# Prompt rows over eight cores instead of seven, the sample put in core 0's last tile, table loads and key products moved

## The diff under test

The prompt is shared by eight cores with 133 query columns each; core 0 has the first 93 prompt rows, and the 32 sample rows in its last tile, with its own modulation columns, its own running sums of decays and masks that part the two (all cores run those operations). The attention masks, the rotary rows and the rotated keys are loaded at key tiles 5 to 7 instead of behind the last key tile. The square sums, decays and products of the keys stand one chunk earlier; the products are multiplied by a scalar per tile on VectorE in 8 operations, where GpSimd multiplied the decays before. ScalarE squares the keys, where GpSimd did. The first part of the inverse stands after chunk 14.

```diff
-NPROMPT = 7
...
-TQ = 148
+TQ = 133
...
-CACHE_T = 5
+CACHE_T, CACHED = 5, 2
 SAMPLE_LO = T - DEC
 STATE_LO = SAMPLE_LO - (CONV - 1)
+FIRST_N = SEQ - TQ * (NCORES - 1)
+FIRST_LO = STATE_LO - FIRST_N
...
-    extra = {0: [("lt", 6), ("dec", 0)], 1: [("lt", 7), ("gc", 0)], 2: [("gt", 0)], 5: [("ss", 0)], 6: [("sx", 0)]}
-    extra[9] = [("ss", 1)]
-    extra[10] = [("sx", 1)]
+    extra = {0: [("lt", 6), ("dec", 0)], 1: [("lt", 7), ("gc", 0)], 2: [("gt", 0)], 4: [("ss", 0)], 5: [("sx", 0)]}
+    extra[8] = [("ss", 1)]
+    extra[9] = [("sx", 1)]
     for h in range(H):
-        extra.setdefault(6 + h, []).append(("df", h))
-        extra.setdefault(7 + h, []).insert(0, ("kk", h))
+        extra.setdefault(5 + h, []).append(("df", h))
+        extra.setdefault(6 + h, []).insert(0, ("kk", h))
+    extra[14] = [("xl", 0), ("inv", 0)]
...
-    extra = {7: [("inv", 0)], 9: [("inv", 1)], 10: [("inv", 2)], 11: [("qs", 0)], 12: [("inv", 3)], 13: [("qk", 0)], 14: [("qk", 1), ("inv", 4)],
+    extra = {9: [("inv", 1)], 10: [("inv", 2)], 11: [("qs", 0)], 12: [("inv", 3)], 13: [("qk", 0)], 14: [("qk", 1), ("inv", 4)],
...
+PROMPT, SAMPLE = 1, 2
+
+
+def stream(core):
+
+    end = SEQ - TQ * (NCORES - 1 - core)
+    slot = np.arange(T)
+    pos = slot - T + end
+    if core == 0:
+        pos = np.where((slot >= FIRST_LO) & (slot < STATE_LO), slot - FIRST_LO, -1)
+    new = pos >= 0
     rest = -end % CHUNK
     pos[:rest] = end + np.arange(rest)
-    return pos, T - end
+    kind = PROMPT * (pos >= 0)
+    if core == 0:
+        cached, sample = slice(CACHE_T * P, CACHE_T * P + PAST), slice(SAMPLE_LO, T)
+        pos[cached], pos[sample] = np.arange(PAST), PAST + np.arange(DEC)
+        kind[cached] = kind[sample] = SAMPLE
+        new[sample] = True
+    return pos, kind, new
...
+def last_tile_parts(core):
+
+    i = np.arange(P)
+    part = (i >= SAMPLE_LO - (T - P)) * (core == 0)
+    last = part == part[-1]
+    return part, last
+
+
+def part_constants(core):
+    i, j = np.indices((P, P))
+    part, last = last_tile_parts(core)
+    same = part[:, None] == part[None, :]
+    columns_out = np.tile(np.where(last, 0.0, NEG)[None, :], (P, 1))
+    parts = [same & (i <= j), np.tile(last[:, None], (1, P)), np.where(same & (i <= j), 0.0, NEG), columns_out]
+    return np.ascontiguousarray(np.concatenate(parts, axis=1), dtype=np.float32)
...
-def attention_masks(pos):
-    keys = pos >= 0
-    q = pos[T - QW:]
-    seen = keys[None, :] & (np.maximum(pos, 0)[None, :] // CHUNK <= q[:, None] // CHUNK)
-    seen |= q[:, None] < 0
+def attention_masks(pos, kind, new):
+    chunk = np.maximum(pos, 0) // CHUNK
+    q, asks = slice(T - QW, T), (kind * new)[T - QW:]
+    seen = (kind[None, :] == asks[:, None]) & (chunk[None, :] <= chunk[q][:, None])
+    seen |= asks[:, None] == 0
...
-            if u >= H + 4:
-                sp_key_products(sp, u - H - 4)
+            if u >= H + 3:
+                sp_key_products(sp, u - H - 3)
             sp.dma_start(raw[u], w_in[:, :, D + P * u:D + P * u + P]).then_inc(s_raw[u % N_RAW], 16)
-        sp_key_products(sp, 4)
-        sp_key_products(sp, 5)
+        for h in range(5, H):
+            sp_key_products(sp, h)
         for i, (name, width, parts) in enumerate(Q_UNITS):
-            if i in (1, 2):
-                sp_key_products(sp, 5 + i)
...
-        for t in range(4, NT + 3):
-            sp_latent(sp, t)
-        sp.wait_ge(s_kT, NT)
-        sp.dma_start(blk_rot, a["late_constants"][:, 0:2 * P]).then_inc(s_late, 16)
-        sp.dma_start(late, a["late_constants"][:, 2 * P:NEXT]).then_inc(s_late, 16)
-        for n in range(2):
-            sp.dma_start(masks[n], a["attention_masks"][n]).then_inc(s_msk, 16)
-        sp.dma_start(krT, scr["krT"]).then_inc(s_msk, 16)
-        for t in range(NT + 3, 2 * NT):
+        for t in range(4, 2 * NT):
+            if t == 5:
+                sp.wait_ge(s_on, 2)
+                sp.dma_start(masks[0], a["attention_masks"][0]).then_inc(s_msk, 16)
+            if t == 6:
+                sp.dma_start(masks[1], a["attention_masks"][1]).then_inc(s_msk, 16)
+            if t == 7:
+                sp.dma_start(krT, scr["krT"]).then_inc(s_msk, 16)
+                sp.dma_start(late, a["late_constants"][:, 2 * P:NEXT]).then_inc(s_late, 16)
+            if t == NT + 3:
+                sp.wait_ge(s_kp, NT)
+                sp.dma_start(blk_rot, a["late_constants"][:, 0:2 * P]).then_inc(s_late, 16)
...
+            pe.wait_ge(s_ps, 16)
+            for b, every, own in ((0, cst[:, K_INC:K_INC + P], part_sums[:, 0:P]), (1, ones, part_sums[:, P:2 * P])):
+                cols = out[:, 512 * b:512 * b + TH]
+                pe.matmul(cols, every, wide(g_rate), start=True, stop=True)
+                x = pe.matmul(cols.rearrange("p (h t) -> p h t", t=NT)[:, :, NT - 1], own, g_rate[:, :, NT - 1], start=True, stop=True)
...
-                    act.activation(xT[:, k, lo:hi], xT[:, k, lo:hi], ACT.Identity, scale=G[:, k:k + 1], bias=mod[:, k:k + 1]).then_inc(s_u, 1)
+                    for own, a0, a1 in ((0, lo, min(hi, SAMPLE_LO)), (1, SAMPLE_LO, hi)):
+                        if a1 > a0:
+                            x = act.activation(xT[:, k, a0:a1], xT[:, k, a0:a1], ACT.Identity, scale=G[:, k, own:own + 1], bias=mod[:, 0, k, own:own + 1])
+                    x.then_inc(s_u, 1)
...
+        if u < H:
+            act.drain()
+            act.activation(ksqr[:, u], kc[:, u], ACT.Square).then_inc(s_ksq, 1)
...
-                dve.wait_ge(s_eb, t + 1)
+                dve.wait_ge(s_exp, t + 1)
+            if kind == "qk":
+                dve.wait_ge(s_eb, H)
...
-            dve.tensor_tensor(b, b, g_beta[:, heads], ALU.mult)
+            dve.scalar_tensor_tensor(b, b, -1.0, g_beta[:, heads], ALU.mult, ALU.mult)
             dve.drain()
-            dve.tensor_tensor(g_eb[:, heads], b, g_edl[:, heads], ALU.mult)
+            dve.scalar_tensor_tensor(g_eb[:, heads], b, -1.0, g_edl[:, heads], ALU.mult, ALU.mult)
...
-            dve.tensor_copy(gq[:, t, QA:TQ], E[:, t % 2, NT - 1])
+            if t == 0:
+                dve.wait_ge(s_pm7, 16)
+            dve.tensor_tensor(gq[:, t, QA:TQ], E[:, t % 2, NT - 1], part_masks[:, P:2 * P], ALU.add)
             dve.drain()
             for i in range(NT):
-                x = dve.scalar_tensor_tensor(E[:, t % 2, i], E[:, t % 2, i], g_cum[:, t, i:i + 1], cst[:, K_LOW:K_LOW + P], ALU.subtract, ALU.add)
+                low = cst[:, K_LOW:K_LOW + P] if i < NT - 1 else part_masks[:, 0:P]
+                x = dve.scalar_tensor_tensor(E[:, t % 2, i], E[:, t % 2, i], g_cum[:, t, i:i + 1], low, ALU.subtract, ALU.add)
             x.then_inc(s_sub, 1)
         if kind == "kk":
             if t >= 2:
                 dve.wait_ge(s_nls[t % 2], 16 * N_PIECES * (t // 2))
-            dve.scalar_tensor_tensor(OUT[:, t % 2], side8(job), -1.0, E[:, t % 2], ALU.mult, ALU.mult).then_inc(read_by(job), 2)
+            for i in range(NT):
+                x = dve.scalar_tensor_tensor(OUT[:, t % 2, i], side8(job)[:, i], g_b[:, t, i:i + 1], E[:, t % 2, i], ALU.mult, ALU.mult)
+            x.then_inc(read_by(job), 2)
...
-                dve.scalar_tensor_tensor(yt[:, j], src, gate[:, j:j + 1], xq[:, j], ALU.mult, ALU.add).then_inc(s_or, 1)
+                for own, cols in enumerate((slice(0, TQ - DEC), slice(TQ - DEC, TQ))):
+                    x = dve.scalar_tensor_tensor(yt[:, j, cols], src[:, cols], gate[:, j, own:own + 1], xq[:, j, cols], ALU.mult, ALU.add)
+                x.then_inc(s_or, 1)
...
+            pool.dma_start(part_masks, a["part_constants"][:, 2 * P:4 * P]).then_inc(s_pm7, 16)
...
-            pool.tensor_tensor(E[:, t % 2], E[:, t % 2], g_b[:, t].unsqueeze(2).to_broadcast([P, NT, P]), ALU.mult)
-            pool.drain()
-            pool.tensor_copy(ATA[:, t], E[:, t % 2, NT - 2, A_LO:P])
-            pool.tensor_copy(ATB[:, t], E[:, t % 2, NT - 1]).then_inc(s_eb, 1)
+            pool.tensor_scalar(ATA[:, t], E[:, t % 2, NT - 2, A_LO:P], g_b[:, t, NT - 2:NT - 1], None, ALU.mult)
+            pool.tensor_scalar(ATB[:, t], E[:, t % 2, NT - 1], g_b[:, t, NT - 1:NT], None, ALU.mult).then_inc(s_eb, 1)
...
-        if kind == "C" and 1 <= t <= H:
-            pool.wait_ge(s_silu, t)
-            pool.tensor_tensor(ksqr[:, t - 1], kc[:, t - 1], kc[:, t - 1], ALU.mult).then_inc(s_ksq, 1)
-        if kind == "Cend":
+        if kind == "xl":
             for i in range(2):
                 pool.wait_ge(s_nls[i], 16 * N_PIECES * (H // 2))
             pool.dma_start(wide(Xt.rearrange("p s j i -> p s (j i)")), scr["diag"].rearrange("b t h s j i -> (b t h) (s j i)")).then_inc(s_xl, 16)
+        if kind == "Cend":
```

More of the change, by code:

```diff
@@ L73 @@
 K_ID, K_ONE, K_INC, K_LOW, K_SEL = 0, P, 2 * P, 3 * P, 4 * P
-NCST = 4 * P + 1
+NCST = 4 * P + 2
 X_BLK, X_ROT, X_COS = 0, P, 2 * P
@@ L78 @@
 NCOL = 132
-TAB_LO = [0, 132, 204, 220, 284, 300, 321]
-NTAB = 577
+TAB_LO = [0, 132, 204, 220, 284, 300, 324, 333]
+NTAB = 589
```

(104 more changed lines are left out.)

3 lines of the change are left out of this document (2 added, 1 removed).

## The program it belongs to

```python
def _layer(x, c, pos, conv_buf, s0, past_ckv, past_kr, p):
    shift, scale, gate = jnp.split(c @ p['w_ada'] + p['b_ada'], 3, axis=-1)
    h = _rms(x, p['norm_gain']) * (1 + scale[:, None, :]) + shift[:, None, :]
    (qkv_raw, z_a, beta_raw, alpha_raw, q_raw, ckv_raw, kr_raw, z_b, g_a, g_b) = _split_in(h @ p['w_in'])
    o_a, conv_new, s_new = _deltanet(qkv_raw, beta_raw, alpha_raw, conv_buf, s0, p)
    o_b, ckv_new, kr_new = _mla(q_raw, ckv_raw, kr_raw, pos, past_ckv, past_kr, p)
    u_a, u_b = o_a * jax.nn.silu(z_a), o_b * jax.nn.silu(z_b)
    merged = jax.nn.sigmoid(g_a) * (u_a @ p['w_o_dn']) + jax.nn.sigmoid(g_b) * (u_b @ p['w_o_mla'])
    return x + gate[:, None, :] * (merged @ p['w_out']), conv_new, s_new, ckv_new, kr_new
# _deltanet: causal convolution of width 4 and silu over q, k, v; keys and queries normalised;
# in chunks of 64: L = tril(k k^T * beta * decay), inv(I + L), then a scan over the chunks that
# carries the state S of each of 8 heads.
# _mla: keys and values from a latent of 512, 8 heads of 128 + 64 (rotary), softmax over the keys
# of the query's own chunk and the chunks before it.
# _layer runs once for the prompt (c_prompt, zero state) and once for the sample (c_sample, cached state).
```

## Where the time went without the edit

| | |
|---|---|
| median of 3 runs | 790.77 us (789.51 to 791.64) |
| the profiled execution | 792.8 us, span 791.0 us (core 4; the cores lie between 778.8 and 791.0) |
| TensorE busy | 726.6 us, 92% |
| VectorE busy | 445.6 us, 56% |
| ScalarE busy | 267.8 us, 34% |
| GpSimd busy | 115.2 us, 15% |
| DMA | 95.52 MB, 121 GB/s on the mean |
| query and gate chunks, 128x148 (L773) | 832 matmul records, 113.8 us busy |
| output chunks, 128x148 (L1087) | 384 matmul records, 49.7 us busy |
| key and value chunks, 128x512 (L750) | 768 matmuls, 177.9 us busy |
| one 128x128 scalar_tensor_tensor of VectorE that reads PSUM (L1678) | 344 ns |
| one 128x1024 tensor_scalar of VectorE that reads PSUM (L1483, most of its group) | 980 ns |
| one weight unit of 1 MB (w_in), issue to landing | 7.8 us |

### Its profile

How to read it: one execution, slowest core, us unless ns; L and a number is a source line. 1 busy time by engine, 2 the same in 40 slices (tenths; PEclk the granted TensorE clock), 3 DMA queues, 4 the chain that set the end, 5 groups by cost and what they waited for, 6 DMA issues and landing times.

```text
span 791.0 us, 13656 instructions; the slowest of 8 cores (778.8 to 791.0 us)
## 1 busy us (share of the span) xinstructions
PE 726.6 (92%) x5307; PEld 615.4 (78%) x5307; DVE 445.6 (56%) x1043; ACT 267.8 (34%) x445; POOL 115.2 (15%) x117
## 2 busy tenths in 40 slices
PE   3479899999999999899879999999899879999998
PEld 0158898787888888899879999997677657366998
DVE  0634776756787986788731135555886603566221
ACT  4156334522345252113412234345444314333100
POOL 0155112312042121041000000001111011000000
PEclk9999999999999999999989999999999989999999
DMA  8992323222344364867785451116601421500285
GB/s 245 288 279 75 83 66 106 73 54 48 84 94 103 88 135 88 240 192 198 218 222 142 127 106 56 54 56 186 185 31 41 92 82 41 138 1 1 90 249 171
DMA packets 113120, 95.52 MB, mean 121 GB/s; under 512 B 29424, under 2 KB 105456, under 8 KB 112800
## 3 DMA queue, kind: packets, MB, share of 16 engines
q1 hardware_dynamic: 110368, 85.12, 39.8%
q0 software_dynamic: 2688, 9.54, 4.2%
HBM read 87.61 MB, written 7.03 MB: 120 GB/s over the span
## 4 chain that ended last, share of the span: by engine, by line
PE 71%; DVE 9%; DMA 8%; SPq 4%; ACT 3%; issue 3%; DVEq 2%; POOL 0%; ACTq 0%
PE PS L750 19%; PE PS L773 12%; PE PS L949 6%; PE PS L1087 4%; PE PS L737 3%; DMA region<-in_w_in 3%; DMA region<-in_w_out 2%; PE PS L721 2%; PE PS L890 2%; PE PS L886 2%; SPq L624 2%; PE PS L813 2%; PE PS L1050 2%; PE PS L1022 2%; DMA region<-in_w_ada 2%
## 5 line engine op out<-in xcount | busy, mean ns | idle before, releaser
L750 PE MATMUL PS<-region,region 128*128 128x512 f32 x768 | 177.9, 391 | 0.6 <-DVE region L1478 0.6
L750 PEld LDWEIGHTS PS<-region,region 128*128 128x128 f32 x768 | 143.1, 188 | 31.9 <-issue 1.7
L773 PE MATMUL PS<-Hq,region 128*128 128x148 f32 (+1 forms) x832 | 113.8, 296 | 5.6 <-DMA region<-in_w_in 3.7
L773 PEld LDWEIGHTS PS<-Hq,region 128*128 128x128 f32 x832 | 109.4, 194 | 7.1 <-DMA region<-in_w_in 4.5
L949 PE MATMUL PS<-region,region 128*128 128x512 f32 x384 | 95.0, 402 | 11.7 <-POOL region L1941 6.6
L949 PEld LDWEIGHTS PS<-region,region 128*128 128x128 f32 x384 | 72.2, 192 | 30.8 <-POOL region L1941 7.0
L1487 DVE SCALAR_TENSOR_TENSOR region<-PS,tab,region 128x148 f32<-128x148 f32 (+3 forms) x72 | 70.4, 978 | 5.5 <-issue 0.2
L1941 POOL TENSOR_TENSOR region<-region,region 128x512 fp32r<-128x512 f32 x16 | 22.1, 1386 | 228.9 <-ACT region L1351 228.9
L1087 PE MATMUL PS<-region,region 128*128 128x148 f32 x384 | 49.7, 290 | 0.5 <-DMA region<-in_w_out 0.3
L1087 PEld LDWEIGHTS PS<-region,region 128*128 128x128 f32 x384 | 48.6, 190 | 1.2 <-DMA region<-in_w_out 0.8
L737 PE MATMUL PS<-region,region 128*128 128x296 f32 x240 | 35.4, 308 | 1.2 <-ACTq L1144 1.2
(11 more groups left out here) (304 smaller groups left out, 1112.8 us busy)
## 6 DMA issues: line engine op xcount, KB each, us to landing
region<-in_w_in SPq DMA_DIRECT2D x20, 1024.0 KB, 7.8
region<-in_w_in SPq DMA_DIRECT2D x24, 512.0 KB, 5.2
region<-in_w_ada SPq DMA_DIRECT2D x16, 512.0 KB, 8.9
region<-in_x SPq DMA_DIRECT2D x8, 512.0 KB, 11.7
region<-scratch_gcum POOLq DMA_DIRECT2D x8, 512.0 KB, 5.8
region<-in_w_ada SPq DMA_DIRECT2D x4, 1024.0 KB, 5.6
region<-scratch_latT SPq DMA_DIRECT2D x16, 256.0 KB, 3.6
region<-in_w_o_dn SPq DMA_DIRECT2D x4, 1024.0 KB, 9.2
```

The lines of the kernel that those rows point to most:

```text
L750: last = pe.matmul(PS[:, 2 * (u % 2) + b], w[u % 2][:, k], x[:, k, 512 * b:512 * b + 512], start=(k == 0 and first), stop=(k == KD - 1 and ...
L773: x = pe.matmul(PS[:, n % 4, 0:HQ - lo], w[:, k, P * half:P * half + P], Hq[:, k, lo:HQ], start=(k == 0), stop=(k == KD - 1))
```

## Timing with the edit

The edit saved 1.3% of the run time.

The kernel after takes 780.97 us (median of 4 runs, lowest 779.35) against 790.75 us: a ratio of 0.9869, 95% interval 0.9849 to 0.9888, so 9.8 us faster. In some executions two or more cores are granted only 0.93 to 0.95 of the clock and the kernel takes longer (one of the four here, and the profiled executions of `inv_late` and `tables_late` further down), so that of those two kernels only the waits are used and, for `inv_late`, the cores at 0.978 or more.

The account below looks back on a forecast made before the run. The prediction took TensorE to set the pace nearly everywhere, its waits differing by stage. It summed -8 -2 -4 -1.5 +3 = -12.5 us, giving 778.3 us; it predicted 778 us, range 770 to 787.

Parts of the forecast that it names:

- the costs of the rest: Outside the inverse columns: +1 us for eight key multiplications per head, +1 us for small pieces at the start.
- Tables loaded earlier: Value products: spreading tables over key tiles removes most of a 6.6 us wait and 2.5 us behind it; -8 us.
- Narrower chunks: Query and output chunks: 133 of 148 columns, about 0.2 us less per chunk; counted -2, -4 and -1.5 us.
- The first 26 query chunks: Query chunks up to about 410 us: DMA at 0.92, so they soon wait for weights; -2 us.
- the last 26 query chunks: The 26 query chunks around the state recurrence: DMA to spare; -4 us.
- the output: Output chunks at the end: a weight unit lands in 8.46 us, about two units of TensorE work; -1.5 us.
- First inverse columns ahead of the last convolution: Last value chunk: the first inverse columns stand ahead of its convolution; +1 us.
- VectorE in the convolution chunks: Key products: eight 344 ns multiplications per head replace one of about 1 us, bringing VectorE close to full; +1 us.
- the start: Start of the kernel: small pieces; +1 us.
- the strongest way to a slower kernel: Convolution chunks: VectorE, waiting in order for products, stores and the inverse's load, becomes the bound; over 16 us, 794 us.

Follow-up runs that it names:

- inv_late: The kernel after with the first inverse columns back at query chunk 7, their load staying after chunk 14: 787.22 us, ratio 0.9939.
- tables_late: The kernel after with masks, rotary rows and rotated keys loaded behind the last key tile and the wait for all transposed keys: 799.94 us.

## Review

### Why the time came out near the prediction, and what the prediction had wrong

**The main cause.** Two gains and one loss make the measured 9.8 us. With 133 columns in place of 148 and nothing else (the first 93 prompt rows left out) the kernel before took 781.23 us in place of 790.75 (ratio 0.9871). With the earlier tables as well it took 773.36 us (0.9777). The whole change took 780.97 us (0.9869), because it puts the first columns of the inverse ahead of the last convolution on VectorE: with those columns moved one convolution later and nothing else it took 772.62 us (0.9774). That is 0.7 us from the two gains alone, so the rest of the change costs nothing that these runs can tell. I predicted 778 us, within a range of 770 to 787, and the time came out near it partly by luck. I had put the columns of the inverse about 7 us too low, and the narrow chunks and the costs of the rest 2 us each on the other side.

**Tables loaded earlier: right.** I said that SyncE held the last latent tiles behind 1 MB of masks, that a hole of 6.6 us and a stretch at low clock would go, and counted 8 us. Adding the early tables to the narrow chunks took 7.9 us off (781.23 to 773.36). With the tables late again, and the inverse columns out of the convolution's way, the kernel took 779.73 us, against 772.62 with both early tables and the columns out of the way: 7.1 us. From the first key product to the first score the median core took 6.0 us less with the early tables in both pairs (125.1 to 119.1, and 128.3 to 122.3). Between 625 and 645 us TensorE was busy for 13.43 us at a granted clock of 0.83 before and for 20.00 us at 1.00 after. Another 3 us of that stage (122.3 against 119.1) come from another part of the change that no run isolates.

The clock in that stretch was a mix of full clock and half, 2.4 and 1.2 GHz. The Trainium skill, "TensorE: Matmul & The Clock Gate", Part 1, lists these two as the states to be seen, and beside them a third at 13/16 of the clock. The traces here agree: the clock records of the kernels before and after hold 1.0 and 0.5 alone, and those of two kernels hold 0.81 too: the one with only the first inverse columns put back at query chunk 7, for 149 us on two cores, and the one with only the tables put back, for 144 to 161 us on all eight. The half-clock stretch that followed the hole before is absent after.

**Narrower chunks: right in the mechanism, undersized.** I took 0.2 us off a chunk, and the chain shows 1.82 us where it showed 2.02. Of the 15 us that this makes I counted 7.5, because weight loads would take the rest. With the columns alone the kernel gained 9.5 us (790.75 to 781.23), 7.2 of it in the query stage of the median core and 2.5 in the output. The first 26 query chunks, where I had seen the DMA at 0.92 of its time, gained 0.4 us (66.7 to 66.3) where I had counted 2. There nearly all of it was lost: waits for weights rose from 3.7 to 5.9 us in the slowest cores, and what took the rest no run parts. The terms that were too small are those of the later chunks: the last 26 query chunks gained 5.7 us (169.3 to 163.6) where I had counted 4, and the output 2.5 where I had counted 1.5.

**First inverse columns ahead of the last convolution: the step that failed.** I counted +1 us. In the order walked by VectorE the columns stand between the convolutions of chunks 14 and 15, and open with a wait for blocks that GpSimd asks for at 307.7 us. On the slowest core VectorE stood 7.33 us. For the first 5.2 us of that chunk 15's matmuls had not ended, so the convolution could not have begun; for the last 2.1 it was held by the load. Then came 4.2 us of columns, and the convolution started at 323.0 us instead of 317.2. TensorE's third query chunk, which needs that chunk's PSUM banks, waited 8.4 us instead of 1.7, and from 316 to 329 us the granted clock was 0.78. On all eight cores the columns took 4.2 us and the load added 0 to 2.1, and TensorE waited 6.4 to 8.4 us. So the +1 was below the columns' own work, which delays the convolution one for one, and left no room for the load. The load is 1 MB and took 11.0 us, with four weight loads of 1 MB issued by SyncE within 16 us from 304.8 us on and the DMA at 0.79 of its time between 316 and 329 us. In the kernel before the same load took 12.1 us and nobody waited for it, since the first columns stood at query chunk 7. That the weight loads are what makes it slow is an argument from the trace; no run took them away.

The price in the kernel's time, about 8 us, is larger than what the query stage shows on the median core (233.2 against 229.7 us). It lies in the slowest cores. On the three cores where the load added 2 us the query stage took 235.3 to 238.2 us, against 225.2 to 232.8 with the columns one convolution later. On the other five, although TensorE waited 2 to 5 us more for the convolution there too, it took 227.2 to 232.7 against 227.1 to 232.0, and only one of them lost more than 1 us. Those three cores were granted 0.83 to 0.87 of the clock between 380 and 420 us, and the five 0.91 to 1.00; the cores of the kernel with the columns later had 0.88 to 0.96. This is one execution of each, and no run parts the load from the columns, so how the 8 us divide between them is open. Between the two slowest cores (spans of 779.4 and 770.1 us) the query stage holds 4.9 us and the output chunks 3.5, where the core of the kernel after waited 2.6 us for weights. Why the output chunks of that core waited is open too.

The Trainium skill, "TensorE: Matmul & The Clock Gate", under "Architectural detail: the array is 16× 32×32, not 1× 128×128", states that VectorE's queue is strictly first in, first out. This trace agrees: chunk 15's matmuls had ended 2.1 us before the blocks landed, and nothing of its convolution ran until the columns were done.

**VectorE in the convolution chunks, and the start.** I feared that eight multiplications per head in place of one would fill VectorE and priced the strongest way to a slower kernel on it. That did not happen: VectorE went from 22.04 to 22.95 of 26 us between 268 and 294 us, and TensorE waited there in neither kernel. I had priced the eight at 8 times 344 ns, 1.7 us more than the wide one. In VectorE's timeline after, eight in a row take 2.15 us, and the wide one took 1.22 before, so it is 0.9 us more per head. The key and value chunks took 1.7 us more on the median core all the same (197.8 to 199.5, forecast +1), and the start 0.6 us more (115.8 to 116.4, forecast +1).

### What to carry to other kernels

When a list of jobs is walked in order by an engine that others wait for, put a job that nobody needs yet behind the work that others do need, and price both its own time and any wait for a load that opens it: one place in the list was worth about 8 us here, with the same instructions. Subtract from such a wait the time in which the next job could not have begun anyway: of 7.33 us only 2.1 counted. When a change has several parts, build it up from the kernel before one part at a time: the columns alone were as fast as the whole, which is how the loss came to light. A DMA that looks nearly full in one stretch warns of that stretch and not of the rest: the first half of the query chunks gained 0.4 us here and the second 5.7.

### What the runs showed of the hardware that I had not expected

- Two kinds of load of 1 MB in the same 30 us took different times to land: 11.0 us for the blocks of the inverse, issued by GpSimd, and 8.6 us at the median for SyncE's four weight loads.
- Eight multiplications of 128x128 in a row on VectorE took 2.15 us, though each is listed with 340 ns: their durations overlap and don't add.
- The time from the first score block to the first output chunk was 48.6 us on the median core in all six kernels of the table, while the query stage varied by 7 us between them.
